# Seven further places for modulation weights, column sums and a new order at the expert picks

**Trace summary.** One profiled execution on the slowest core, in us unless ns is written; L12 is line 12 of the kernel. 1 busy time (PEld: TensorE's weight loads), 2 busy tenths in 40 slices (PEclk: granted clock), 3 DMA queues, 4 the chain that ended last, 5 costly groups with the idle time before them and its releaser, 6 DMA issues.

```text
span 2938.8 us, 31192 instructions
## 1 busy us (share of the span) xinstructions
PE 2014.2 (69%) x10214; PEld 1324.3 (45%) x10214; DVE 1804.0 (61%) x3268; ACT 886.2 (30%) x1397; POOL 1026.2 (35%) x1078
## 2 busy tenths in 40 slices
PE   7988600555338645368500357998899999998998
PEld 5546300112122212233100014887788778887887
DVE  3555799805791555961689403766666666765765
ACT  4433300001121010311000002555555655564555
POOL 1001477676475574665777672001000000000000
PEclk9999855788758878679655578999899999998999
DMA  7786899999999999999999996664156556542564
GB/s 267 250 294 220 309 410 409 409 409 409 409 409 409 409 399 409 406 357 409 409 410 409 409 409 260 189 187 161 50 178 186 176 164 187 173 152 79 183 189 141
DMA packets 237517, 860.00 MB, mean 293 GB/s; under 512 B 27326, under 2 KB 27812, under 8 KB 237148
## 3 DMA queue, kind: packets, MB, share of 16 engines
q0 software_dynamic: 147456, 536.94, 46.0%
q1 hardware_dynamic: 88028, 318.85, 32.6%
q10 hardware_dynamic: 1920, 2.82, 0.3%
HBM read 857.43 MB, written 1.05 MB: 292 GB/s over the span
## 4 chain that ended last, share of the span: by engine, by line
PE 45%; DMA 22%; DVE 14%; issue 9%; POOL 7%; ACT 2%; DVEq 1%; ACTq 0%; SPq 0%; POOLq 0%
PE ps L1664 11%; PE ps L1677 7%; DMA sb_arena<-in_peer_u,sb_arena 7%; DVE sb_arena L2835 7%; PE ps L1666 6%; DMA sb_arena<-in_peer_v,sb_arena 5%; DMA sb_mod<-in_peer_v,sb_arena 5%; POOL sb_arena L836 5%; PE ps L942 5%; PE ps L1423 3%; PE ps L1175 2%; DMA sb_w<-in_ada_w 2%; PE ps L1371 1%; PE ps L1034 1%; DVE sb_w_lo L688 1%
## 5 line engine op out<-in xcount | busy, mean ns | idle before, releaser
L688 DVE TENSOR_TENSOR sb_w_lo<-sb_w,sb_w_hi 128x1024 fp32r<-128x1024 f32 (+2 forms) x386 | 456.0, 1212 | 199.3 <-ACT sb_w_hi L674 198.8
L1664 PE MATMUL ps<-sb_xT,sb_w_hi 128*128 128x512 f32 x1408 | 501.9, 399 | 0.0
L2835 DVE CUSTOM_DVE_ANT_0 sb_arena<-sb_arena,ps 128x1024 f32<-128x1024 f32 x384 | 456.1, 1218 | 57.2 <-DMA sb_arena<-in_peer_u,sb_arena 47.9
L674 ACT ACTIVATE sb_w_hi<-sb_w 128x1024 fp32r<-128x1024 f32 (+2 forms) x397 | 399.2, 1041 | 207.7 <-DMA sb_w<-in_ffn 85.7
L836 POOL DMA_INDIRECT sb_arena<-in_peer_v,sb_arena x384 | 367.9, 958 | 186.9 <-issue 100.5
L836 POOL DMA_INDIRECT sb_arena<-in_peer_u,sb_arena x384 | 361.9, 942 | 193.0 <-DVE sb_arena L2835 96.3
L1666 PE MATMUL ps<-sb_xT,sb_w_lo 128*128 128x256 f32 x1408 | 395.6, 281 | 0.0
L1423 PE MATMUL ps<-sb_arena 128*32 128x512 f32 x1536 | 262.7, 817 | 179.1 <-DMA sb_arena<-in_peer_v,sb_arena 176.4
L1664 PEld LDWEIGHTS ps<-sb_xT,sb_w_hi 128*128 128x128 f32 x1408 | 265.1, 188 | 65.1 <-issue 0.5
L1666 PEld LDWEIGHTS ps<-sb_xT,sb_w_lo 128*128 128x128 f32 x1408 | 266.5, 189 | 3.1
L1413 PE MATMUL ps<-sb_ident,sb_arena 128*128 128x128 f32 x4 | 1.9, 474 | 330.0 <-DVE sb_arena L2845 330.0
(11 more groups left out here) (470 smaller groups left out, 3434.3 us busy)
## 6 DMA issues: line engine op xcount, KB each, us to landing
sb_w<-in_ffn SPq DMA_DIRECT2D x264, 512.0 KB, 3.5
sb_w<-in_ada_w SPq DMA_DIRECT2D x112, 512.0 KB, 5.5
sb_w<-in_peer_w_q SPq DMA_DIRECT2D x48, 512.0 KB, 8.2
sb_w<-in_kv_w SPq DMA_DIRECT2D x32, 512.0 KB, 11.0
sb_w<-in_fox_w_in SPq DMA_DIRECT2D x24, 512.0 KB, 3.2
sb_w<-in_ma_w_vo SPq DMA_DIRECT2D x16, 512.0 KB, 6.3
sb_w<-in_sb_w_q SPq DMA_DIRECT2D x16, 512.0 KB, 13.3
sb_w<-in_sb_w_out SPq DMA_DIRECT2D x16, 512.0 KB, 13.3
```

The lines of the kernel that those rows point to most:

```text
L674: nc.scalar.activation(columns_of(st, q, WH[:, pos % RING, :]), columns_of(st, q, W[:, pos % RING, :]), ACT.Copy).then_inc(hi_ready, 1)
L688: e.tensor_tensor(lo, w, hi.bitcast(F32), ALU.subtract).then_inc(lo_ready, 1)
L1664: mm(PS[:, bank, :].rearrange("p (x s) -> p x s", x=2), w[0][:, k, :], XTB[:, k, :, :], start=k == 0, stop=k == KD - 1, skip_group_check=True)
L2835: v.tensor_tensor_reduce(out=x, in0=x, in1=PS[:, 0:2, :].rearrange("p a b -> p (a b)"), scale=1.0, scalar=0.0, op0=ALU.mult, op1=ALU.add, ...
```

**Timings so far.**

- median of 3 runs: 2940.22 us (2938.59 to 2943.57)
- profiled execution: 2940.56 us, span 2938.8 us
- TensorE busy: 69% of the span
- VectorE, ScalarE, GpSimd busy: 61%, 30%, 35%
- moved by DMA: 860 MB, mean 293 GB/s
- of that, expert gathers: 536.94 MB

**Task.**

```python
def ada_mod(c, w, b):
    return jnp.einsum('bd,de->be', jax.nn.silu(c), w) + b

def first_block(x, c, ada_w, ada_b, ...):
    for layer in range(DEPTH):
        sh1, sc1, g1, sh2, sc2, g2 = jnp.split(ada_mod(c, ada_w[layer], ada_b[layer]), 6, axis=-1)
        h = modulate(rmsnorm(x, norm_mix_g[layer]), sh1, sc1)
        if layer < N_A_LAYERS:
            y = mlstm_mixer(h, ma_w_in[layer], ...)
        else:
            if layer == N_A_LAYERS:
                k_sh, v_sh = shared_kv(x, c, kv_ada_w, kv_ada_b, kv_norm_g, kv_w, k_norm_g)
            y = stick_breaking_mixer(h, k_sh, v_sh, ...)
        x = x + g1[:, None, :] * y
        h = modulate(rmsnorm(x, norm_ffn_g[layer]), sh2, sc2)
        x = x + g2[:, None, :] * peer_ffn(h, peer_w_q[layer], peer_sub_keys[layer], peer_u[layer], peer_v[layer])
    return x

def peer_ffn(h, w_q, sub_keys, peer_u, peer_v):          # for each block of 128 tokens
        q = jnp.einsum('td,de->te', xb, w_q).reshape(PEER_BLOCK, PEER_HEADS, 2, PEER_QDIM // 2)
        s = jnp.einsum('thpk,pnk->thpn', q, sub_keys)
        s_top, i_top = lax.top_k(s, PEER_TOPK)
        ...
        g_top, pos = lax.top_k(cand, PEER_TOPK)
        expert = jnp.take_along_axis(cand_idx, pos, axis=-1)
        g = jax.nn.softmax(g_top, axis=-1)
        u = jnp.take(peer_u, expert, axis=0)
        act = jax.nn.gelu(jnp.einsum('thkd,td->thk', u, xb), approximate=False)
        vv = jnp.take(peer_v, expert, axis=0)
        return jnp.einsum('thk,thkd->td', g * act, vv)
```

**Change tried.**

- Seven places outside the ring take the first seven quarters of the mLSTM stage, of the second norm and of the queries. The sync engine asks for them behind the eighth weight unit of the query-key product, the sixth of the output projection and the sixth of the query projection; a place is loaded again once TensorE has used it (`early_used`). The ring carries 21 quarters fewer.
- Eight blocks that are needed as columns (`COLUMNS`) are summed as columns at once, by four matmuls of one moving column, straight into `gain_cols`. The 32 transposes in `gains_turned` go.
- Order at the picks: the key products of the second token block, with `late_scored`, stand ahead of `gains_turned` and of the fifth modulation block. VectorE gives the list of the first half (`picked`) before its gates; the gates follow behind the first sort of the second half (`gated`). GpSimd waits for `gated` at row 8, and no longer for `gains_turned` at row 12.
- `own_column` shares its memory with a place, so it is filled after the last early quarter is used.

```diff
+        COLUMNS = {14: 76, 15: 80, 26: 84, 27: 88, 12: 92, 13: 96, 24: 100, 25: 104}
+        EARLY_UNITS = {"mlstm": 7, "norm": 7, "queries": 7}
+        EARLY_SLOT = [A[:, 16384:17408], A[:, 17408:18432], own_column[:, :, :].rearrange("p a b -> p (a b)"),
+                      KVMOD[:, 0:D], KVMOD[:, D:2 * D], MOD[:, 0:D], MOD[:, D:2 * D]]
...
+            m = 4 * n + u
+            assert m >= st["early"]
+            if st["kind"] == "queries" and n < AMONG:
+                return st["unit0"] + 9 + m // 2 + m - st["early"]
+            return st["ada0"] + m - st["early"]
...
+            def load_early(st):
+
+                sp.wait_ge(SEM["h_ready"], NT)
+                for m in range(st["early"]):
+                    i, c = st["early0"] + m, st["ada"][m // 4]
+                    if i >= len(EARLY_SLOT):
+                        sp.wait_ge(early_used, i - len(EARLY_SLOT) + 1)
+                    sp.dma_start(EARLY_SLOT[i % len(EARLY_SLOT)],
+                                 d["ada_w0"][4 * c + m % 4] if c < 12 else d["ada_w1"][4 * (c - 12) + m % 4]
+                                 ).then_inc(early_loaded[i % len(EARLY_SLOT)], 16)
...
+                        if st["kind"] == "queries" and q == 5:
+                            load_early(st)
...
+                        if st["weights"] == "ma_w_out" and q == 5:
+                            load_early(STAGES[st["n"] + 1])
+                        if st["weights"] == "ma_w_qk" and q == 7:
+                            load_early(STAGES[st["n"] + 2])
...
+            def own_columns():
+
+                pool.wait_ge(early_used, early_before)
+                pool.memset(own_column[:, :, :], 0.0)
...
+                    if r == 8:
+
+                        claim("gated", 1)
...
-                    if r == 12:
-
-                        claim("gains_turned", 1)
...
+                if is_early(st, n, u):
+                    i = st["early0"] + 4 * n + u
+                    pe.wait_ge(early_loaded[i % len(EARLY_SLOT)], (i // len(EARLY_SLOT) + 1) * 16)
+                    w, used_ = EARLY_SLOT[i % len(EARLY_SLOT)], early_used
...
+                if c in COLUMNS:
+                    for b in range(4):
+                        ins = mm(PS[:, spare_pair(st, n)[1], b:b + 1], PARTIAL[0:k, n % 2, b * P:(b + 1) * P],
+                                 groups_sum[0:k, c:c + 1], start=True, stop=True)
+                    ins.then_inc(SEM["whole_ready"], 1)
+                    return
...
-                    for n, x in enumerate((mod(1), KVMOD[:, D:2 * D], mod(0), KVMOD[:, 0:D])):
-                        for k_ in range(KD):
-                            tr(PS[:, 3, 128 + KD * n + k_:129 + KD * n + k_], x[0:1, k_ * P:(k_ + 1) * P], ident[0:1, 0:1])
...
-                whole(st, AMONG - 1)
                 pe.wait_ge(SEM["query_low"], at(st, "query_low", 8))
                 key_products(0, 8, 4)
+                whole(st, AMONG - 1)
+                pe.wait_ge(SEM["score_out2"], at(st, "score_out2", 1))
+                key_products(1, 0, 4)
                 pe.wait_ge(SEM["whole_taken"], at(st, "whole_taken", AMONG))
+                key_products(1, 8, 6).then_inc(SEM["late_scored"], 1)
                 gains_turned()
                 products(st, AMONG)
-                pe.wait_ge(SEM["score_out2"], at(st, "score_out2", 1))
-                key_products(1, 0, 4)
-                key_products(1, 8, 6).then_inc(SEM["late_scored"], 1)
...
+                scores_taken(1, 4, 8)
+                scores_taken(1, 5, 12).then_inc(SEM["score_out2"], 1)
                 modulated(st, 3)
                 top_exp(0)
-                scores_taken(1, 4, 8)
-                scores_taken(1, 5, 12).then_inc(SEM["score_out2"], 1)
...
-                for half in range(2):
-                    if half:
-                        dve.wait_ge(SEM["score_out2"], at(st, "score_out2", 1))
-                    best_halves(PICK_FIRST[half])
-                    best_pairs(PICK_FIRST[half])
-                    chosen(st, PICK_FIRST[half], half)
+                first, second = PICK_FIRST
+                best_halves(first)
+                best_pairs(first)
+                dve.wait_ge(early_used, early_before)
+                chosen(st, first)
+                dve.drain().then_inc(SEM["picked"], 1)
+                dve.wait_ge(SEM["score_out2"], at(st, "score_out2", 1))
+                best_halves(second)
+                gates(st, first, 0)
+                dve.drain().then_inc(SEM["gated"], 1)
+                best_pairs(second)
+                chosen(st, second)
+                dve.drain().then_inc(SEM["picked"], 1)
+                gates(st, second, 1)
```

More of the change, by code:

```diff
@@ L286, in build @@
         stored = sem("stored")
+        early_loaded = [sem(f"early_loaded{n}") for n in range(len(EARLY_SLOT))]
+        early_used = sem("early_used")
         keys_loaded = sem("keys_loaded")
@@ L304, in build @@
                  "weights_turned", "wide_ready",
-                 "late_scored", "gains_taken", "parts_ready", "whole_ready", "whole_taken", "claimed",
+                 "late_scored", "gains_taken", "gated", "parts_ready", "whole_ready", "whole_taken", "claimed",
                  "mix_taken", "x_ready", "norm_root", "normed", "tile_turned", "tile_taken", "col_ready", "col_taken",
@@ L380, in build @@
         units_before = 0
+        early_before = 0
         norms_before = 0
@@ L392, in build @@
             st["ada0"] = units_before + st["units"]
-            units_before += st["units"] + len(st.get("ada", ())) * KD // 2 + len(st.get("loads", ()))
+            st["early0"] = early_before
+            st["early"] = EARLY_UNITS.get(st["kind"], 0) if st["n"] and st.get("ada") else 0
+            early_before += st["early"]
+            units_before += st["units"] + len(st.get("ada", ())) * KD // 2 + len(st.get("loads", ())) - st["early"]
             st["split0"] = split_before
@@ L441, in unit_at @@
             if st["kind"] == "queries":
-                return st["unit0"] + q + 2 * max(q - 8, 0)
+                return st["unit0"] + q + max(2 * (q - 8) - st["early"], 0)
             return st["unit0"] + q
@@ L448, in chunk_at, with is_early @@
                 return st["unit0"] + 8 * n + 4 * (u // 2) + 2 + u % 2
+            m = 4 * n + u
+            assert m >= st["early"]
             if st["kind"] == "queries" and n < AMONG:
-                return st["unit0"] + 9 + 6 * n + 3 * (u // 2) + u % 2
-            return st["ada0"] + 4 * n + u
+                return st["unit0"] + 9 + m // 2 + m - st["early"]
+            return st["ada0"] + m - st["early"]
+        def is_early(st, n, u):
+            return 4 * n + u < st["early"]
         def window(w):
@@ L804, in _ @@
             pool.drain().then_inc(consts_ready, 1)
[L805 to L809, removed]
+            def own_columns():
+                pool.wait_ge(early_used, early_before)
+                pool.memset(own_column[:, :, :], 0.0)
+                pool.drain()
+                pool.affine_select(out=own_column[:, :, :], in_=own_column[:, :, :], compare_op=ALU.not_equal, fill=1.0,
+                                   base=0, pattern=[[1, 32], [-1, 32]], channel_multiplier=0)
+                pool.drain().then_inc(consts_ready, 1)
             def weave(st):
@@ L877, in queries @@
                     lower_query(n)
+                own_columns()
             for st in STAGES:
@@ L1026, in product @@
             def product(st, n, u, bank):
-                pos = chunk_at(st, n, u)
-                pe.wait_ge(w_loaded[pos % RING], (pos // RING + 1) * 16)
-                w = W[:, pos % RING, :].rearrange("p (k n) -> p k n", n=TW)
+                if is_early(st, n, u):
+                    i = st["early0"] + 4 * n + u
+                    pe.wait_ge(early_loaded[i % len(EARLY_SLOT)], (i // len(EARLY_SLOT) + 1) * 16)
+                    w, used_ = EARLY_SLOT[i % len(EARLY_SLOT)], early_used
+                else:
+                    pos = chunk_at(st, n, u)
+                    pe.wait_ge(w_loaded[pos % RING], (pos // RING + 1) * 16)
+                    w, used_ = W[:, pos % RING, :], unit_used
+                w = w.rearrange("p (k n) -> p k n", n=TW)
                 for k in range(2):
@@ L1035, in product @@
                              start=kk < 4, stop=kk >= 4)
-                ins.then_inc(unit_used, 1)
+                ins.then_inc(used_, 1)
             def whole(st, n):
@@ L1958, in gains_taken @@
                 f(gain_cols[:, 74:76], PS[:, 3, 70:72], ACT.Copy)
-                f(gain_cols[:, 92:108], PS[:, 3, 144:160], ACT.Copy)
                 f(ss[:, 0:16], PS[:, 3, 72:88], ACT.Copy)
@@ L1962, in gains_taken @@
                 for n in range(2 * KD):
-                    f(gain_cols[:, 76 + n:77 + n], PS[:, 3, 128 + n:129 + n], ACT.Copy, scale=ss[:, n:n + 1])
+                    f(gain_cols[:, 76 + n:77 + n], gain_cols[:, 76 + n:77 + n], ACT.Copy, scale=ss[:, n:n + 1])
```

(22 more changed lines are left out.)

**Forecast.** The prediction took the first third of a millisecond as bound by a chain alternating between TensorE and 512 KB weight loads. It summed 17.7 + 5 + 6 - 6, about 23 us gained, to forecast 2917 us, range 2904 to 2932.

**After the run.** Change in run time: -0.59%.

The changed kernel takes 2922.95 us (median; 2922.59 to 2926.4), against 2940.47 us: a ratio of 0.9941, 95% interval 0.9929 to 0.9954, or about 17.5 us less. The profiled execution has a span of 2921.1 us, 17.7 us less. The forecast was 2917 us with a range of 2904 to 2932.

A forecast was written before the change was run, and what follows sets the result against it.

The forecast's parts named there:

- a gain ahead of the gathers passes to the end: Before the first expert gathers: time gained there should reach the kernel's end, less whatever bytes are moved behind their start.
- this return: At the gathers' start: about five quarters still to come, 2.6 MB, giving back 6 us at 409 GB/s.
- the first three transfers of the chain: Waits for ada_w in the mLSTM stage, behind it and in the norm stage, all taken as gone: 17.7 us.
- The norm stage, 6.1 us: Norm stage: its 6.1 us wait for ada_w was taken as gone.
- The pauses for query weights, 5 us: Query projection: of several pauses of 3.5 to 4.5 us, 5 us counted as gained, because TensorE is nearly full there.
- The new order at the picks, 6 us: At the picks: 6.0 us of late key products stood behind transposes and another modulation product; 6 us counted for reordering.
- the sync queue, held at early loads: Slower case, chance 0.05: in-order queue puts 9 us ahead of projection weights in all three stages, 27 us lost, 2950 us.

The follow-up runs named there:

- the execution that took 2957 us: Profiled execution of the changed kernel with early places for the mLSTM stage alone, none for norm and queries; that kernel measured 2941.42 us, ratio 0.9996 to the kernel before.

**Why the forecast came out a little too fast.**

**The main cause.** The kernel became 17.5 us faster (2940.5 to 2922.95 us) because modulation weights were loaded ahead into places outside the ring, chiefly those of the norm in front of the queries and those of the queries. With all the places taken out, and the column sums and the new order at the picks left in, it took 2941.0 us (1.0008 of the time before). Without the norm's places alone it took 0.9986 of the time before, without those of the queries 0.9972, with all of them 0.9941. These shares can't be added: taken out one group at a time, the places cost 13 us (norm), 9 us (queries) and 6 us (mLSTM), each open by some 5 us; that is 28 us together, but all at once they cost 20 us.

**That a gain ahead of the gathers passes to the end, less the bytes that are moved behind their start: right.** From the first gathers up to about 1760 us the transfers run at 405 to 410 GB/s in nearly all stretches, before and after. The first gather is issued at 312.1 us in place of 334.5, and 83.6 MB have come by then in place of 85.6. The 2.0 MB cost 4.9 us, and 22.4 - 4.9 gives the 17.5 us. In five more kernels with some of the places taken out or the old order at the picks, and in one with none of them, the same sum met the change of the span within 2 us. The forecast had 6 us for this return. The Trainium skill, Perfetto Trace Analysis, "Roofline", puts the ceiling of a single busy core at its 16 DMA engines, about 435 GB/s together; the trace agrees in kind, with a mean busy share of 1.03 over the 16 engines at a lower figure, 409 GB/s.

**That the first three transfers of the chain, 5.0, 6.6 and 6.1 us, are waits that go: wrong for the first two.** This is the step that failed. A transfer in the chain of waits is drawn over its whole flight, and TensorE worked on beside it. What TensorE waited for is in the waits of the engine (line, releaser: us in total, times, longest). In the kernel before, from 136 to 250 us:

```profile
PE ps L1034 <- DMA sb_w<-in_ada_w: 8.6, 6, 4.2
```

That is 8.6 us, where the three flights add to 17.7. In the changed kernel, from 134 to 240 us:

```profile
PE ps L1080 <- DMA sb_w<-in_ada_w: 3.5, 5, 2.5
```

By stage, the waits of TensorE for these weights are:

| where | forecast to go (flight), us | TensorE waited before, us | after, us |
|---|---|---|---|
| mLSTM stage | 5.0 | 1.2 | 0.2 |
| behind it, beside the head norm | 6.6 | 3.3 | 3.3 |
| norm stage | 6.1 | 4.2 | none |

So the first wait was small, and the second did not go at all. It only left the chain of waits, which now runs there through the head norm's own work on ScalarE and VectorE: from the start of the head norm to the output projection it takes 18.1 us in place of 19.3.

The mLSTM stage is bound by TensorE, at 5.24 us for a head where none waits (products at 139.27, 144.51 and 149.76 us before), and the head norm behind it starts only 1.5 us earlier. TensorE's granted clock was 0.91 in this stage of the changed kernel's trace and 1.00 before. In four kernels whose trace has 1.00 there, the stage takes, from its first modulation product to the head norm, 46.0 and 45.5 us without these places and 43.5 and 44.1 us with them. Nor did the places keep the transfers busy: with the seven quarters in them and the ring full, these fell to 143 GB/s from 140 to 160 us (367 GB/s in the same stretch with these places left out), and a 5.95 us transfer is back in the chain behind them, for which TensorE waited 0.2 us. Left out alone, the mLSTM places cost about 6 us (0.9961 against 0.9941, intervals of 0.0013 each way); put in alone, they bring 3.5 us (0.9996 against 1.0008, not clear of nothing). Some 2 to 6 us stand where the forecast had 11.6, and why these estimates differ stays open.

**The norm stage, 6.1 us: right in kind, and near in size by luck.** Here nothing else was left for TensorE to do while the quarters came. From the end of the output projection to the first query product it takes 12.0 us in place of 20.0, and 20.4 us when only these places are taken out. The whole kernel is then 10.9 us longer by its span and 13 us by the ratios. The windows of this stretch, first of the kernel before:

```profile
228.24:248.21 19.97, 11.32 (x53) 4.19 (x53) 10.43 (x15) 9.06 (x17) 2.36 (x1) 0.83 0.74 271
```

```profile
225.29:237.33 12.04, 7.59 (x53) 3.41 (x53) 10.44 (x15) 9.02 (x17) 2.37 (x1) 1.00 0.76 263
```

Of the 8.0 us, 4.2 are idle time of TensorE, the wait that went. The other 3.7 us, which the forecast put at nothing, are the same 53 matmuls at a mean granted clock of 1.00 in place of 0.83. In the kernel before, TensorE stood without work from 233 us on, the clock fell to 0.50 (1.2 GHz) at about 236 us, and it was back at 1.00 (2.4 GHz) at 243 us. All four traces without the norm's places have a mean of 0.82 to 0.91 in this stretch, the four with them 1.00.

**The pauses for query weights, 5 us: right.** From the start of one group of key products to the start of the next it takes 38.3 us in place of 45.1. TensorE's idle time in it fell from 8.2 to 3.5 us, near the 5 us counted. The rest, 2.0 us, is work of TensorE that became shorter or moved behind this stretch. The transfers of query weights in the chain flew 3.5 to 4.5 us each, but TensorE's pauses were 0.7 to 2.0 us. Without the query places alone the stretch takes 48.3 us, and the kernel 9 us more; 3.4 us of these 10.0 are idle time, and 6.6 us are the same matmuls at a mean granted clock of 0.86 in place of 1.00.

**The new order at the picks, 6 us: the start came, the gain did not.** Between the last modulation product in the query projection's loop and the first gather the time went from 18.0 to 11.9 us. Putting the old order back, without the transposes, made it 14.4 us and left the kernel at 0.9934 of the time before, against 0.9941. The transfers show why: in those stretches 4.3 MB came before, 2.0 MB with the new order and 4.1 MB with the old order put back. At 409 GB/s these are 10.4, 4.9 and 9.9 us of transfers, so the queues stood idle for about 7.6, 7.0 and 4.5 us. Asking for the gathers earlier only put them ahead of modulation quarters that had to come anyway.

**That the sync queue, held at early loads, would put 9 us ahead of the projection weights: it did not.** The output projection takes 23.4 us in place of 23.7, the first half of the query projection 26.2 us in both. TensorE's waits show none for a load into one of the seven places.

Term by term, the starts gained in the traces stand against the forecast like this: 2.9 us up to the end of the output projection (11.6 forecast), 8.0 in the norm stage (6.1), 6.7 in the second half of the query projection (5), 4.8 from there to the first gather (6), and 4.9 given back (6): 17.5 us where the forecast had 23. The sum came that near partly by luck: the first two waits were taken far too large, the norm stage and the queries too small.

**What to carry to other kernels.**

A transfer in a chain of waits says when bytes flew, not how long an engine stood still; size a prefetch by the engine's own idle time in that stage, and expect it from stages where the engine has nothing else to run. Then look at the granted clock of the matmuls behind such a wait: in the norm stage it was worth 3.7 us beside 4.2 us of idle time. Ahead of a stretch whose queues are full, count idle transfer time: an earlier start of that stretch is worth only the idle time that it takes from the queues, since bytes that then come behind it cost their time there. The Trainium skill, Perfetto Trace Analysis, "Optimization Strategy", says that a kernel whose busiest engine changes over time may gain from interleaving its regimes; here taking bytes out of the norm stage, which stood waiting for them, made that stage 8.0 us shorter, and taking as many out of the mLSTM stage, which TensorE bound anyway, brought some 2 to 6 us.

**What the runs showed of the hardware that was not expected.**

The same query product of 216 matmuls took 26.2 us in the kernel before and in the changed one, and 27.7 us with the norm's places left out, at a mean granted clock of 1.00 and 0.94. The windows over it, first of the changed kernel:

```profile
237.30:263.50 26.20, 26.17 (x218) 26.18 (x219) 11.55 (x16) 11.78 (x18) 6.20 (x3) 1.00 0.72 245
```

And without the norm's places:

```profile
245.10:272.80 27.70, 27.69 (x219) 27.69 (x219) 11.53 (x16) 11.76 (x18) 6.23 (x3) 0.94 0.69 232
```

The difference lies at the start of the product: without the norm's places the clock was 0.60 and 0.55 from 246 to 250 us and 1.00 behind that. The two other kernels without them took 27.7 us as well, and all four with them 26.2 us. In all three slow ones TensorE had stood idle just before, but it had done so in the kernel before too, at a clock of 1.00; what decides it stays open. The 96 matmuls of the output projection took 22.1 us at a clock of 1.00 in two kernels (without the mLSTM places, and with the old order at the picks) and 23.4 to 23.7 us at 0.93 to 0.94 in five.

Over the whole time up to the first gather the mean clock was between 0.93 and 0.99 in the kernel before, the changed one and five of the others, and 0.89 in the execution that took 2957 us. The head norm started between 180.4 and 183.8 us in four kernels whose program is the same up to there: at 180.4 and 180.6 us where the clock in the mLSTM stage was 1.00, at 183.4 and 183.8 us where it was 0.89 and 0.91. So single traces resolve the mLSTM places' few microseconds only where the clock is the same.
